# Two VectorE reads of the attention result move from the middle of a head pair to its end

**Profiler page.** How to read it: one execution, slowest core, us unless ns; L and a number is a source line. 1 busy time by engine, 2 the same in 40 slices (tenths; PEclk the granted TensorE clock), 3 DMA queues, 4 the chain that set the end, 5 groups by cost and what they waited for, 6 DMA issues and landing times.

```text
span 1370.0 us, 21950 instructions
## 1 busy us (share of the span) xinstructions
PE 1343.5 (98%) x8393; PEld 1080.1 (79%) x8393; DVE 752.5 (55%) x1120; ACT 595.7 (43%) x930; POOL 0.2 (0%) x4
## 2 busy tenths in 40 slices
PE   7899999999999999999999999999999999999998
PEld 5677777777788888888887877778888888888886
DVE  5677888887464343343465644457543433434555
ACT  5555566555353142241345655554431322413442
POOL 0000000000000000000000000000000000000000
PEclk9899999999999999999999999999999999999999
DMA  4321322321333333333234221124333333332323
GB/s 154 94 64 48 75 64 73 65 73 47 115 105 105 95 93 96 90 105 94 91 95 156 88 59 51 60 68 147 93 108 92 93 108 92 94 105 86 98 80 106
DMA packets 42343, 124.17 MB, mean 91 GB/s; under 512 B 3952, under 2 KB 12720, under 8 KB 41776
## 3 DMA queue, kind: packets, MB, share of 16 engines
q1 hardware_dynamic: 33472, 117.08, 28.4%
q10 hardware_dynamic: 8816, 6.33, 2.2%
HBM read 119.17 MB, written 4.23 MB: 90 GB/s over the span
## 4 chain that ended last, share of the span: by engine, by line
PE 94%; DVE 2%; ACT 2%; issue 1%; DMA 1%; ACTq 0%; SPq 0%; DVEq 0%
PE acc L326 27%; PE acc L328 26%; PE acc L327 26%; PE ps L686 2%; PE ps L478 1%; PE ps L448 1%; PE ps L670 1%; PE ps L701 1%; PE ps L421 1%; DMA work<-rows 1%; ACT wh L295 1%; DVE wl L302 1%; PE ps L326 1%; PE ps L712 1%; PE ps L328 0%
## 5 line engine op out<-in xcount | busy, mean ns | idle before, releaser
L326 PE MATMUL acc<-xh,wh 128*128 128x512 f32 x1008 | 418.8, 415 | 12.7 <-DVE xl L1842 8.6
L328 PE MATMUL acc<-xh,wl 128*128 128x512 f32 x1008 | 396.6, 393 | 0.0
L327 PE MATMUL acc<-xl,wh 128*128 128x512 f32 x1008 | 396.3, 393 | 0.0
L295 ACT ACTIVATE wh<-raw 128x1024 fp32r<-128x1024 f32 x207 | 216.8, 1050 | 183.9 <-DMA raw<-in_weights 156.9
L302 DVE TENSOR_TENSOR wl<-raw,wh 128x1024 fp32r<-128x1024 f32 x207 | 252.8, 1221 | 65.4 <-ACT wh L295 62.5
L326 PE MATMUL acc<-yh,wh 128*128 128x512 f32 x608 | 238.4, 392 | 0.0
L327 PE MATMUL acc<-yl,wh 128*128 128x512 f32 x608 | 236.9, 390 | 0.0
L328 PE MATMUL acc<-yh,wl 128*128 128x512 f32 x608 | 236.8, 390 | 0.0
L326 PEld LDWEIGHTS acc<-xh,wh 128*128 128x128 f32 x1008 | 190.9, 189 | 55.5 <-DVE wl L302 10.9
L328 PEld LDWEIGHTS acc<-xh,wl 128*128 128x128 f32 x1008 | 190.9, 189 | 41.0
L327 PEld LDWEIGHTS acc<-xl,wh 128*128 128x128 f32 x1008 | 191.4, 190 | 37.6 <-issue 4.3
(11 more groups left out here) (248 smaller groups left out, 1104.6 us busy)
## 6 DMA issues: line engine op xcount, KB each, us to landing
raw<-in_weights SPq DMA_DIRECT2D x208, 512.0 KB, 3.5
work<-rows ACTq DMA_DIRECT2D x16, 256.0 KB, 7.0
h<-in_xT SPq DMA_DIRECT2D x4, 512.0 KB, 6.5
proj<-work ACTq DMA_DIRECT2D x2, 1024.0 KB, 4.4
work<-proj SPq DMA_DIRECT2D x2, 1024.0 KB, 8.2
outT<-h SPq DMA_DIRECT2D x8, 256.0 KB, 2.4
cst<-in_cst SPq DMA_DIRECT2D x1, 640.0 KB, 3.8
work<-in_pT SPq DMA_DIRECT2D x1, 512.0 KB, 4.6
```

The source lines that it names most:

```text
L295: nc.scalar.activation(slot(u)[0][:], raw[u.const % 2][:], ACT.Copy).then_inc(hi_done, 1)
L326: nc.tensor.matmul(dst[:], hi, mh[:, k, :], start=(n == 0), stop=False)
L327: nc.tensor.matmul(dst[:], hi, ml[:, k, :], start=False, stop=False)
L328: mm = nc.tensor.matmul(dst[:], lo, mh[:, k, :], start=False, stop=(n == KT - 1))
```

**Old kernel.**

- median of 3 runs: 1371.83 us (1365.6 to 1372.54)
- profiled execution, its own time: 1371.83 us
- its span in the trace: 1370.0 us
- TensorE matmul busy: 1343.5 us, 98%
- VectorE busy: 752.5 us, 55%
- ScalarE busy: 595.7 us, 43%
- chain that ended last: TensorE 94%, VectorE 2%, ScalarE 2%, DMA 1%
- granted TensorE clock, mean: 0.995 of full speed

**Task.**

```python
def stick_breaking_attention(q, k, v):          # 8 heads of 64
    for qb in range(s_len // Q_BLOCK):          # Q_BLOCK = 128
        z = jnp.einsum('bqhd,bkhd->bhqk', qi, kj) * scale
        causal = s_pos < t_pos
        log_beta = jax.nn.log_sigmoid(z)
        log_rem = jnp.where(causal, jax.nn.log_sigmoid(-z), 0.0)
        suffix = lax.cumsum(log_rem, axis=3, reverse=True) - log_rem
        weights = jnp.where(causal, jnp.exp(log_beta + suffix), 0.0)
        o = jnp.einsum('bhqk,bkhd->bqhd', weights, vj)
...
def second_block(...):
    hn = rms_norm(h, norm1_g[i])
    proj = hn @ w_in[i]
    a_b, a_c, a_h, q, k, v, c_u, c_v = jnp.split(proj, split_idx, axis=-1)
    y_a = a_b * short_conv(a_c * a_h, conv_w[i])
    q = rms_norm(q, q_norm_g[i]); k = rms_norm(k, k_norm_g[i])
    y_b = stick_breaking_attention(q, k, v)
    y_c = spatial_gating(gelu(c_u), gelu(c_v), sgu_norm_g[i], sgu_w[i], sgu_b[i])
    h = h + jnp.concatenate([y_a, y_b, y_c], axis=-1) @ w_out[i]
    f = jnp.square(jax.nn.relu(rms_norm(h, norm2_g[i]) @ w_ff1[i]))
    h = h + f @ w_ff2[i]
    ...
```

**Patch.** In VectorE's program for one pair, the wait for attend and the two reads of ps[3] (into yh and yl) move from behind `lo(2)` to the end of the pair's program: behind `normal(1)` and `gating()` in a pair with a successor, behind the last `dve_take` in the fourth. The instructions, their operands and all other programs stay as they are.

```diff
@@ -1746,12 +1746,6 @@
             softplus(1)
             dve_take(dve, i, 1, kr if normed else conv_in[1])
             lo(2)
-            dve.wait_ge(av_d, i)
-            nc.vector.tensor_scalar(yh[:, bass.ds(b + 2, 1), :], ps[3][:].unsqueeze(1), 1.0, None, ALU.mult)\
-              .then_inc(ah_d, 1)
-            dve.wait_ge(ah_d, i)
-            nc.vector.tensor_tensor(yl[:, bass.ds(b + 2, 1), :], ps[3][:].unsqueeze(1),
-                                    yh[:, bass.ds(b + 2, 1), :].bitcast(F32), ALU.subtract).then_inc(al_d, 1)
             if normed:
                 normal(0)
                 dve.wait_ge(vt_mm, i)
@@ -1765,6 +1759,12 @@
             else:
                 dve.wait_ge(vt_mm, PAIRS)
                 dve_take(dve, i, 3, conv_in[3])
+            dve.wait_ge(av_d, i)
+            nc.vector.tensor_scalar(yh[:, bass.ds(b + 2, 1), :], ps[3][:].unsqueeze(1), 1.0, None, ALU.mult)\
+              .then_inc(ah_d, 1)
+            dve.wait_ge(ah_d, i)
+            nc.vector.tensor_tensor(yl[:, bass.ds(b + 2, 1), :], ps[3][:].unsqueeze(1),
+                                    yh[:, bass.ds(b + 2, 1), :].bitcast(F32), ALU.subtract).then_inc(al_d, 1)
 
         def dve_conv(dve, t):
 
```

**Forecast.** The prediction took TensorE to bound the kernel, with 98% of the span. To 1371.8 us it added 6.0 us for three waits and 0.5 us for starting up again, making 1378.3 us, range 1373.5 to 1384.5.

**After the run.** New time over old: 1.0051, so slower.

| | before | after |
|---|---|---|
| median, runs of the same comparison | 1369.37 us (6 runs) | 1377.74 us (6 runs) |
| ratio to before, 95% interval | | 1.0051 [1.0036, 1.0066] |
| profiled execution, its own time | 1371.83 us | 1373.80 us |
| its span | 1370.0 us | 1372.0 us |
| TensorE busy within 800 to 912 us of the span | 112.00 us | 106.27 us |

What follows compares the result with a forecast made beforehand.

Steps and rivals of the forecast that it cites:

- even chances for a loss within and over half a per cent: For the whole kernel: faster 0.04, same 0.48, slower 0.48, with 0.47% more time, just at the bound of half a per cent.
- three waits of TensorE: At the three pair boundaries, the next pair's scores wait for al_d about 2.00 us each, 6.0 us in all.
- 0.5 us for starting up again: At the three pair boundaries: an estimate of 0.5 us in all for TensorE starting up again three times.
- the clock: Behind TensorE's waits the granted clock could fall, about 1.7 us lost each; taken as less likely, no chance of its own.
- the dear case: Three falls of the granted clock, of the 1.7 us kind seen in the first block, would give 1383 us; less likely.
- The fourth pair: Behind the fourth pair the reads have slack: the gating matmuls needing them come some 10 us later; no cost counted.
- The other side: VectorE's earlier normalisation and unit splits shorten a wait later in the pair and repay the stall: 1371 us; faster overall 0.04.
- The base: The time of the kernel before, from which the forecast was summed: 1371.8 us.

**Why the prediction was right, and where a step of it was off.**

The prediction said 1378.3 us, 6.5 us more than before, with even chances for a loss within and over half a per cent: three waits of TensorE, one at each boundary between pairs, at 2.00 us each, and 0.5 us for starting up again. Measured were 1377.74 us against 1369.37 us, a ratio of 1.0051 [1.0036, 1.0066], about 7.0 us. The mechanism was right; two terms of the sum were not.

**The main cause is TensorE's wait for the two VectorE reads of ps[3] at the three boundaries between pairs.** The reads stand behind the scaling of the pair's last projection unit, which waits for the last matmul of that unit; the next pair's scores overwrite ps[3] and wait for the reads. The changed kernel's trace shows three waits of 1.76, 1.99 and 1.98 us where the kernel before has none, and the attention stage, from the second pair's transposes to the first matmul behind the fourth pair, grew from 105.03 to 110.91 us. With the same reads one place earlier in the first three pairs, ahead of that scaling, the waits were gone, the stage took 105.03 us, and the time was that of before, ratio 1.0005 [0.9996, 1.0014].

**The size of the wait.** The prediction chained the row of the scaling and the rows of the two reads and got 2.00 us a boundary, 6.0 us in all. The scores were delayed by 1.82, 2.06 and 2.04 us, 5.9 us. Adding durations along the new chain, from the event that releases it to the one that the next engine waits for, came within 0.1 us of the whole, in part because small errors cancelled. VectorE took 2.01, 2.10 and 2.11 us from the start of the scaling to the end of the second read, not 2.19; TensorE's scores started 0.14 to 0.15 us behind that end, not at once; and at the first boundary the scaling stood 0.20 us behind the start of the transposes, not 0.34 as at the second, from which all three were priced.

**The 0.5 us for starting up again was not there on top.** No row of the trace before gave it. The one lag that the changed kernel shows, 0.14 to 0.15 us between the second read and the scores, 0.43 us in all, lies inside the delays above, and the stage without a fall of the clock grew by 5.88 us, those delays alone.

**The step that was off: the clock.** The prediction took a fall of the granted clock behind the waits for the less likely case, because dense matmuls precede them, and left it out of the sum. In two of four traces of the changed kernel the clock did fall behind the second of the three waits (0.83 and 0.74 in two stretches of 4 us), which made the stage 112.58 and 112.56 us, 1.67 and 1.65 us more than without a fall; in the stage of the kernel before, with no wait, the clock stayed at 1.00. The loss of one fall was sized rightly, 1.7 us, read from a fall in the first block; the three falls at once that it named as the dear case did not occur in the four. Put in as about half a fall an execution, it is 0.8 us, and with the 5.9 us of the waits makes 6.7 of the measured 7.0 us. That is near the 0.5 us that stood in the sum for another reason: the total came out close partly by luck, because one term stood in for another.

**The fourth pair.** The prediction gave its reads slack, because the gating matmuls that wait for them come some 10 us later. With only the fourth pair's reads moved the ratio was 0.9994 [0.9985, 1.0003]. In the changed kernel they end at 916.12 and the gating matmuls start at 924.76, 8.6 us later.

**The other side.** That an earlier normalisation of q and earlier splits would pay the stall back was the strongest way to no loss. The stage shows no such gain: with the reads out of the middle of the pair and no wait at its end, it took 105.03 us, the same as before to the hundredth. Nor did the normalisation of q come earlier: it waits for ScalarE, and at the second boundary it started 6.90 us ahead of the transposes in the kernel before (first line) and 6.91 us in the changed one (second line).

```profile
835.57 0.75 DVE L1700 SCALAR_TENSOR_TENSOR work<-work,par 128x512 f32<-128x512 f32 x1 [1.39 <-ACT work L1115]
833.41 0.75 DVE L1700 SCALAR_TENSOR_TENSOR work<-work,par 128x512 f32<-128x512 f32 x1 [7.32 <-ACT work L1115]
```

**The base.** The forecast started from a median of 1371.83 us over three runs; six runs gave 1369.37. So the forecast time came out 0.6 us above the measured one although the forecast difference, 6.5 us, is 0.5 us short of the 7.0 us of the ratio and 1.9 us short of the difference of the medians of six runs: that the absolute time came so close is luck too.

**What to carry to other kernels.**

Before moving a read that frees a buffer, look at what it will queue behind on its own engine, and whether that work waits for the engine which needs the buffer: if so, the move closes a loop, and the slack of an engine that is 55% busy is worth nothing at that place. Here the idle 2.90 us lay just ahead of the scaling, and one place earlier in the program order the reads were free. Price a new wait of TensorE by its length and, where the clock's rows show falls elsewhere in the kernel, by a share of one fall besides: here half a fall for three waits of about 2 us.

**What the hardware showed that was not expected.**

A wait of 2 us between dense stretches was followed by a fall of TensorE's clock in some executions and not in others. Of four traces of the changed kernel, with the same wait of 1.99 us at the same place, the sixteen score matmuls behind it took 2.43, 3.94, 2.43 and 3.67 us; the waits of 1.76 and 1.98 us at the other two boundaries had no fall behind them. The fall began behind the wait, with TensorE busy again: read in windows of half a microsecond, the granted clock of both executions was 1.00 through the wait and up to 846.5 us, 0.68 to 847.0, and then 0.50, the lower level of 1.2 GHz, while the scores had started at 845.92 and 845.64. With two more reads behind the scaling and waits of 3.2 to 3.4 us, two of three in one execution were followed by a fall, each again at about 1.7 us. The Trainium skill, in "TensorE: Matmul & The Clock Gate", section "What's actually happening", says that the clock is gated to one of two levels, 1.2 and 2.4 GHz, by how busy the array has been, and that the same kernel has a different number of slow matmuls at its start from run to run; the traces agree on the two levels, 1.00 and 0.50, and show such a variation in the middle of a kernel, with 2 falls in 4 executions of the same instructions. What tells an execution with a fall from one without was not found here.
